# Norms and modulation split by stream and tile, squares on ScalarE, and other conditioning places in a two-block kernel

## The edit

Start: the identity, five of the vectors, and the tokens are loaded first on ScalarE's queue; the rest of the constants follows the second projection weight on SyncE's queue. Layer 0's vectors are turned and its first segment worked out before the other vectors have landed. Segments (1,2) to (1,5) move into the first attention, all six of block 2 into the second. Norms run by tile with squares on ScalarE (`square`, `start_tile`, `root_tile`, `finish_tile`), transposes and modulation by stream (`turn_half`, `modulate_stream`). The last scatter of block 1 yields the merged final and first norm of block 2, whose context tiles are normed during the experts. Post-norm gains are multiplied into the gate rows before these are broadcast. In block 2 the level mask becomes a predicated copy in place of a product and a sum, head arguments are built by ScalarE's Relu from PSUM, and both post norms take their squares from PSUM by tile and half.

```diff
-    early = [((0, 0), None), ((0, 1), (0, 0)), (None, (0, 1))]
-    first = {1: ((0, 2), None), 3: ((0, 3), None), 5: ((0, 4), (0, 3)), 7: ((0, 5), (0, 4)),
-             8: ((1, 0), None), 10: ((1, 1), (1, 0)), 11: (None, (1, 1))}
-    second = {0: ((1, 2), None), 1: ((1, 3), None), 2: ((1, 4), (1, 3)), 3: ((1, 5), (1, 4)), 4: ((2, 0), None), 5: ((2, 1), (2, 0))}
-    last = {3: ((2, 2), None), 4: ((2, 3), None), 5: ((2, 4), (2, 3)), 6: ((2, 5), None), 7: (None, (2, 4))}
+    early = [((0, 0), None), (None, (0, 0)), ((0, 1), None), (None, (0, 1))]
+    first = {0: ((0, 2), None), 1: ((0, 3), None), 2: ((0, 4), (0, 3)), 3: ((0, 5), (0, 4)), 5: ((1, 0), None), 6: ((1, 1), (1, 0)),
+             7: ((1, 2), (1, 1)), 8: ((1, 3), None), 9: ((1, 4), (1, 3)), 10: ((1, 5), None), 11: (None, (1, 4))}
+    second = {0: ((2, 0), None), 1: ((2, 1), (2, 0)), 2: ((2, 2), (2, 1)), 3: ((2, 3), None), 4: ((2, 4), (2, 3)), 5: ((2, 5), (2, 4))}
...
+            def turn_half(src, s, pool, odd):
+                if odd:
+                    pe.wait_ge(S("xn_ready"), due("xn_ready", 2))
+                for i in range(2):
+                    b = bank(pool)
+                    for j in range(2):
+                        for t in range(2):
+                            at, k = (2 * j + t) * P, 4 * i + 2 * j + odd
+                            mm = turn(b[:, at:at + P], src[:, 2 * s + t, k * P:k * P + P])
+                    mm.then_inc(S("full" + pool), 1)
...
             def mixer(l):
-                pe.wait_ge(S("xn_ready"), due("xn_ready", TILES))
-                turn_streams(xn, range(TILES))
...
+                turn_half(xn, 0, "D", 0)
+                wait_stream()
+                pe.wait_ge(S(f"slot_landed{weights[0]}"), due(f"slot_landed{weights[0]}", 16))
+                in_proj(0, 0)
+                if l:
+                    turn_half(xn, 1, "A", 1)
+                turn_half(xn, 1, "D", 0)
...
+            def start_tile(t):
+                dve.wait_ge(S("squares_ready"), due("squares_ready"))
+                dve.tensor_scalar(inv[:, t:t + 1], ss[:, t:t + 1], 1.0 / D, EPS, ALU.mult, ALU.add).then_inc(S("dve_step"), 1)
+                dve.wait_ge(S("dve_step"), due("dve_step"))
+                dve.reciprocal(inv[:, t:t + 1], inv[:, t:t + 1]).then_inc(S("inv_ready"), 1)
...
+            def finish_tile(t, dst=xn):
+                dve.wait_ge(S("rstd_ready"), due("rstd_ready"))
+                dve.tensor_scalar(dst[:, t, :], X[:, t, :], rstd[:, t:t + 1], None, ALU.mult).then_inc(S("xn_ready"), 1)
...
+            def square(dst, src, total):
+                act.activation(dst, src, ACT.Square, accum_out=total).then_inc(S("squares_ready"), 1)
...
+                def take_last_scatter():
...
+                        dve.tensor_tensor(xg_rows[:, t, :], X[:, t, :], final_gain, ALU.mult).then_inc(S("xg_gain_ready"), 1)
...
+                        dve.tensor_scalar(both[:, 0:1], sums[:, 0:1], 1.0 / D, EPS, ALU.mult, ALU.add).then_inc(S("dve_step"), 1)
+                        dve.tensor_scalar(sums[:, 2:3], both[:, 0:1], EPS, None, ALU.mult).then_inc(S("dve_step"), 1)
+                        dve.tensor_scalar(both[:, 1:2], sums[:, 1:2], 1.0 / D, sums[:, 2:3], ALU.mult, ALU.add).then_inc(S("dve_step"), 1)
+                        dve.reciprocal(both, both).then_inc(S("inv_ready"), 1)
...
-                    dst = att[:, par, :] if l == 0 else lev_tmp
-                    dve.tensor_tensor(dst.rearrange("p (n i) -> p n i", n=4), src, mask, ALU.mult).then_inc(S("freeD"), 1)
-                    if l:
-                        dve.tensor_tensor(att[:, par, :], att[:, par, :], lev_tmp, ALU.add).then_inc(S("dve_step"), 1)
+                    dst = att[:, par, :].rearrange("p (n i) -> p n i", n=4)
+                        dve.copy_predicated(dst, mask.bitcast(mybir.dt.int32).unsqueeze(1).to_broadcast([P, 4, P]), src).then_inc(S("freeD"), 1)
...
             def head_exp(h):
-                act.wait_ge(S("seg_ready"), due("seg_ready"))
-                act.activation(s[:, 0:384], s[:, 0:384], ACT.Exp).then_inc(S("act_step"), 1)
-                act.activation(s[:, 384:768], s[:, 384:768], ACT.Exp, scale=-1.0).then_inc(S("seg_exp_ready"), 1)
+                if h > 1:
+                    act.wait_ge(S("w_ready"), h - 1)
+                act.activation(s[:, 0:256], b[:, 1:257], ACT.Relu, scale=-1.0, bias=cols[:, 16 + h:17 + h]).then_inc(S("act_step"), 1)
+                act.activation(s[:, 256:384], b[:, 129:257], ACT.Relu, scale=-1.0, bias=cols[:, 96 + h:97 + h]).then_inc(S("freeA"), 1)
+                act.activation(s[:, 384:512], b[:, 0:128], ACT.Relu, bias=back_cols[:, h:h + 1]).then_inc(S("act_step"), 1)
+                act.activation(s[:, 512:768], b[:, 0:256], ACT.Relu, bias=back_cols[:, 8 + h:9 + h]).then_inc(S("freeA"), 1)
+                act.activation(s, s, ACT.Exp, scale=-1.0).then_inc(S("seg_exp_ready"), 1)
...
-            post(False)
-            gate_and_gain(1)
-            norm(xn3, range(2))
-            modulate(h3T, 5, 1)
+            for t in range(2):
+                take_y(t, 0, 0)
+                take_y(t, 1, 0)
+                add_y(t, "x2_ready")
...
-            act.dma_start(const[:, :], A["const"]).then_inc(S("const_landed"), 16)
+            act.dma_start(const[:, 0:P], A["const"][:, 0:P]).then_inc(S("ident_landed"), 16)
+            for dst, src in vec_loads[:N_VEC0]:
+                act.dma_start(dst, src).then_inc(S("vecs0_landed"), 16)
```

More of the change, by code:

```diff
@@ L601, in pe_block2 @@
                     next(own)
-                if h in LATE_STEPS[2]:
-                    mod_step(*LATE_STEPS[2][h])
-            broadcast_gate(2, 0, 1)
+            pe.wait_ge(S("post_rows_ready"), 1)
+            for g in range(2):
+                for n in range(2):
+                    q = 64 * g + 32 * n
+                    b = bank("A")
+                    pe.matmul(b[:, :], ident[q:q + 2, q:q + 1].to_broadcast([2, P]), gate_rows[q:q + 2, 2, :],
+                              start=True, stop=True).then_inc(S("fullA"), 1)
             pe.wait_ge(S("o_ready"), due("o_ready"))
@@ L659, in build, with dve_block2 @@
         ff_first = []
-        def dve_block2(dve, T, norm, modulate, add_gated, mod_step):
+        y_jobs = []
+        def dve_block2(dve, T, modulate_stream):
             due = T.step
@@ L664, in bc @@
                 return v.unsqueeze(2).to_broadcast([P, v.shape[1], n])
[L666 to L672, removed]
-            for t in range(2):
[L674 to L678, removed]
+            modulate_stream(4, 0, hT)
+            for t in range(2):
+                dve.tensor_scalar(X[:, t, :], xg_rows[:, t, :], fin[:, 12 + 2 * t:13 + 2 * t], None, ALU.mult).then_inc(S("x1_ready"), 1)
+                dve.wait_ge(S("x1_ready"), due("x1_ready"))
             def take_x(blk):
@@ L1045, in dve_block2 @@
             for t in range(2):
[L1046 to L1062, removed]
-                dve.wait_ge(S("gain_landed"), due("gain_landed", 16))
-                dve.tensor_tensor(gate3_b[:, 0, :], gate3_b[:, 0, :], gain_b, ALU.mult).then_inc(S("dve_step"), 1)
-                dve.wait_ge(S("dve_step"), due("dve_step"))
-                dve.memset(flag, 0.0).then_inc(S("gain_used"), 1)
-                dve.wait_ge(S("gain_used"), due("gain_used"))
@@ L1261, in act_block2, with square_y, root_y @@
                 act.wait_ge(S("oT2_ready_act"), due("oT2_ready_act"))
-            root(2)
-            act.wait_ge(S("gain_used"), due("gain_used"))
-            act.dma_start(gain_b, A["norm_ffn_post_2"][0].partition_broadcast(P)).then_inc(S("gain_landed"), 16)
-            norm(2)
-            modulate(h3T, 5, 1)
+            def square_y(job, t, n):
+                act.wait_ge(S("fullD"), job)
+                square(y_junk, pool_banks["D"][(job - 1) % POOL][:, :], small[:, 110 + 2 * t + n:111 + 2 * t + n])
+            def root_y(t):
+                act.wait_ge(S("inv_ready"), due("inv_ready"))
+                act.activation(small[:, 126 + t:127 + t], small[:, 118 + t:119 + t], ACT.Sqrt).then_inc(S("rstd_ready"), 1)
+                act.wait_ge(S("rstd_ready"), due("rstd_ready"))
+            for t in range(2):
+                for n in range(2):
+                    square_y(y_jobs[2 * t + n], t, n)
+                root_y(t)
+                for n in range(2):
+                    act.wait_ge(S("x2_ready"), due("x2_ready"))
+                    square(y_junk, X[:, t, n * 512:n * 512 + 512], ss[:, 2 * t + n:2 * t + n + 1])
+                root_tile(t)
+            modulate_stream(5, 0, h3T)
             for blk in range(FB):
@@ L1273, in act_block2 @@
                 act.wait_ge(S("ff_silu_ready"), due("ff_silu_ready"))
-            root(2)
+            act.activation(flag_a, zero, ACT.Sqrt).then_inc(S("act_step"), 1)
+            act.wait_ge(S("act_step"), due("act_step"))
+            for n in range(2):
+                for t in range(2):
+                    square_y(y_jobs[4 + 2 * n + t], t, n)
```

(91 more changed lines are left out.)

409 lines of the change are left out of this document (274 added, 135 removed).

## The program it belongs to

```python
def first_block(x, c, ctx, c_ctx, ...):
    for l in range(2):
        mod = silu(c) @ w_ada[l] + b_ada[l]            # six segments of 1024
        mod_c = silu(c_ctx)[None] @ w_ada[l] + b_ada[l]
        h = modulate(rms_norm(x, norm1_g[l]), sh1, sc1)
        hc = modulate(rms_norm(xc, norm1_g[l]), csh1, csc1)
        y, yc = mixer_sublayer(h, hc, ...)
        x = x + g1 * y
        x = x + g2 * expert_choice_ffn(modulate(rms_norm(x, norm2_g[l]), sh2, sc2), ...)
        # layer 0 does the same for the context xc
    return rms_norm(x, final_g)

def second_block(x, c, ctx, c_ctx, ...):
    m_lat = split(silu(c) @ w_mod + b_mod, 6); m_ctx = split(silu(c_ctx)[None] @ w_mod + b_mod, 6)
    h_lat = modulate_2(rms_norm_2(x, norm_mix_pre), m_lat[0], m_lat[1])
    h_ctx = modulate_2(rms_norm_2(ctx, norm_mix_pre), m_ctx[0], m_ctx[1])
    _, y_lat = hybrid_mixer(h_ctx, h_lat, ...)         # GLA: 4 heads, SSD: 8 heads
    x = x + m_lat[2] * rms_norm_2(y_lat, norm_mix_post)
    f = swiglu(modulate_2(rms_norm_2(x, norm_ffn_pre), m_lat[3], m_lat[4]), w_gate, w_up, w_down)
    return x + m_lat[5] * rms_norm_2(f, norm_ffn_post)

def _ssd_scan(xs, dt, a, bm, cm, s0):                  # per head
    cum = cumsum(a); seg = cum[i] - cum[j]
    lmat = exp(where(mask, seg, -inf))
    scores = einsum(cc, bc, lmat); intra = scores @ (xc * dt)
```

## Where the time went without the edit

| what | before |
|---|---|
| median of three runs | 2540.61 us (2540.58 to 2544.02) |
| profiled execution, its own time | 2538.9 us |
| its span | 2537.1 us |
| TensorE / VectorE / ScalarE busy | 2154.7 / 745.2 / 341.6 us |
| transfers, mean | 234 GB/s, 593.17 MB |
| granted TensorE clock, mean | 0.923 |
| TensorE waits for VectorE's scaled rows (L1841), three times | 48.2 us |
| TensorE's first wait, for the vector loads | 28.5 us |

### One profiled run, no edit

One profiled execution on the slowest core, in us unless ns is written; L12 is line 12 of the kernel. 1 busy time (PEld: TensorE's weight loads), 2 busy tenths in 40 slices (PEclk: granted clock), 3 DMA queues, 4 the chain that ended last, 5 costly groups with the idle time before them and its releaser, 6 DMA issues.

```text
span 2537.1 us, 20952 instructions
## 1 busy us (share of the span) xinstructions
PE 2154.7 (85%) x8394; PEld 1014.2 (40%) x8394; DVE 745.2 (29%) x1718; ACT 341.6 (13%) x696; POOL 0.2 (0%) x4
## 2 busy tenths in 40 slices
PE   4988999998889889878999788888886977759997
PEld 2444444444333323245444322222223444328863
DVE  3266010253112222236412311111115588441001
ACT  1045101112000000013301100000001232101000
POOL 0000000000000000000000000000000000000000
PEclk9999999999999999988999889999998978778999
DMA  8117222304999999922953399999993201721432
GB/s 335 68 54 285 93 80 71 115 37 170 429 428 429 429 429 425 418 86 78 346 170 137 155 429 429 428 429 429 423 419 122 100 1 67 291 90 67 154 137 75
DMA packets 106387, 593.17 MB, mean 234 GB/s; under 512 B 8139, under 2 KB 11931, under 8 KB 81587
## 3 DMA queue, kind: packets, MB, share of 16 engines
q1 hardware_dynamic: 102576, 583.42, 57.2%
q10 hardware_dynamic: 3715, 8.42, 0.9%
HBM read 590.77 MB, written 1.05 MB: 233 GB/s over the span
## 4 chain that ended last, share of the span: by engine, by line
PE 70%; DMA 15%; DVE 10%; ACT 2%; issue 2%; ACTq 1%; DVEq 0%
PE bank L1363 22%; PE bank L1660 17%; DMA weight_ring<-in_w_up_e 12%; PE bank L632 6%; PE bank L1312 4%; PE bank L408 3%; PE bank L650 3%; PE bank L1687 3%; PE bank L1329 3%; DMA arena<-in_w_up_e 2%; PE bank L1648 2%; PE bank L1531 2%; PE bank L1609 1%; PE bank L1578 1%; PE bank L1477 1%
## 5 line engine op out<-in xcount | busy, mean ns | idle before, releaser
L1660 PE MATMUL bank<-weight_ring,arena 128*64 128x512 f32 (+1 forms) x1664 | 500.9, 648 | 117.2 <-DMA weight_ring<-in_w_up_e 92.0
L1363 PE MATMUL bank<-weight_ring,arena 128*128 128x512 f32 (+1 forms) x1360 | 575.6, 585 | 7.5 <-issue 4.7
L1363 PEld LDWEIGHTS bank<-weight_ring,arena 128*128 128x128 f32 x1360 | 259.1, 191 | 320.0 <-issue 312.8
L1660 PEld LDWEIGHTS bank<-weight_ring,arena 128*64 128x64 f32 (+1 forms) x1664 | 143.7, 134 | 382.1 <-issue 374.2
L1312 PE MATMUL bank<-const,arena 128*128 128x128 f32 (+4 forms) x824 | 128.0, 311 | 103.8 <-DVE arena L1841 48.2
L1660 PE MATMUL bank<-arena 128*64 128x512 f32 (+1 forms) x384 | 185.0, 638 | 19.6 <-DMA weight_ring<-in_w_up_e 13.5
L1687 PE MATMUL bank<-weight_ring,arena 128*64 128x512 f32 (+1 forms) x800 | 177.8, 593 | 0.9 <-DMA weight_ring<-in_w_down_e 0.9
L1312 PEld LDWEIGHTS bank<-const,arena 128*128 128x128 f32 (+4 forms) x824 | 111.1, 181 | 155.5 <-issue 70.4
L632 PE MATMUL bank<-arena,weight_ring 128*128 128x256 f32 x704 | 154.0, 382 | 1.0 <-DVE small L1889 1.0
L2518 ACT ACTIVATE arena<-bank 64x512 f32<-64x512 f32 (+1 forms) x64 | 37.7, 589 | 827.5 <-PE bank L1660 827.4
L632 PEld LDWEIGHTS bank<-arena,weight_ring 128*128 128x128 f32 x704 | 135.0, 192 | 20.0 <-DVE small L1889 1.4
(11 more groups left out here) (340 smaller groups left out, 1568.2 us busy)
## 6 DMA issues: line engine op xcount, KB each, us to landing
weight_ring<-in_w_gate_e SPq DMA_DIRECT2D x52, 2048.0 KB, 15.7
weight_ring<-in_w_up_e SPq DMA_DIRECT2D x52, 2048.0 KB, 12.3
weight_ring<-in_w_down_e SPq DMA_DIRECT2D x50, 2048.0 KB, 12.4
weight_ring<-in_w_ada SPq DMA_DIRECT2D x24, 2048.0 KB, 10.3
weight_ring<-in_w_in SPq DMA_DIRECT2D x23, 2048.0 KB, 8.1
arena<-in_w_down_e SPq DMA_DIRECT2D x14, 2048.0 KB, 14.2
arena<-in_w_gate_e SPq DMA_DIRECT2D x12, 2048.0 KB, 16.1
arena<-in_w_up_e SPq DMA_DIRECT2D x12, 2048.0 KB, 15.6
```

The source lines that it names most:

```text
L1363: mm = pe.matmul(b[:, 0:c1 - c0], lhs[:, k, t * P:t * P + P], slot_view(r)[:, k, c0:c1], start=(k == 0), stop=(k == ks - 1))
L1660: mm = pe.matmul(banks_[n][c:c + R, :], xgT[:, KH * half + k, e, 0:R], wide(r)[:, k, n * 512:n * 512 + 512], start=(half == 0 and k == 0), ...
```

## Measured

The edit saved 3.4% of the run time.

The changed kernel took 2454.19 us (median of four runs, 2449.76 to 2457.4) against 2540.6 us before: ratio 0.9658, 95% interval 0.9642 to 0.9675, so 3.4% faster. The profiled executions differ by 2537.1 - 2447.8 = 89.3 us of span, 2447.8 us being the span after (2449.76 us by its own time, the fastest of the four).

What follows compares the result with a forecast made beforehand. Outside the two expert stages, bound by weight loads, TensorE was taken as the bound, standing still during serial norms and scan work on VectorE. 109 us off and 18 on make 91 less, discounted by 6: 2456 us, range 2430 to 2484.

Steps and rivals of the forecast that it cites:

- discount: Whole kernel: 6 us taken back from the summed gain of 91 us, for waits that reappear on ScalarE.
- the mixer's close: Block 2, between the last scan head and the output projection, 22.6 us before: 10 us off.
- start, before the first projection: 54.5 us before; identity and five vectors land first, conditioning starts with its weights, 10 MB need about 24 us: 15 off.
- four segments more in the first attention: Four conditioning segments move into the 103.6 us first attention, about 5.5 us of TensorE each: 18 us added.
- entry of layer 1: Block 1's second entry, 19.5 us with four norms in a row; two tiles now normed behind the scatter: 13 us off.
- entry of block 2: 31.1 us with three norms in series; one merged norm of two tiles is left: 19 us off.
- one pass of two off each scan level: Block 2's scan levels lose one of two VectorE passes: 5 us off, an estimate.
- last scan heads without segments: Block 2, 49.1 us after head 2: segments filling TensorE and transfers go, head arguments move to ScalarE: 30 us off.
- between projection and feed-forward: Block 2's norms between projection and feed-forward, 21.6 us before: 10 us off.
- tail: The kernel's last stretch, 13.6 us before: 7 us off.

## Looking back

### Why the prediction held, and which of its terms did not

The forecast was 2456 us, made of nine terms and a discount; 2454.2 us was measured. The direction and the places of the gain were right. That the sum came within 2 us is in part luck: the first attention cost 8 us less than forecast and the last heads gained 4 more, the start, the two entries and the levels gained 11 less, and these misses cancel. The main cause of the outcome: the change removes stretches in which TensorE stood still behind work done one after the other on VectorE and ScalarE. TensorE was busy for 2154.7 us before and 2146.5 after, and stood still for 382.4 and 301.3: 81.1 of the 89.3 us of span. With the places of the conditioning segments and the scan heads' arguments changed alone the kernel took 2515.4 us, which is 25 of the 86 us between the medians; the other 61 us come with the norms, the first loads, the level masks and the mixer's close.

| term of the forecast | forecast | measured in the traces |
|---|---|---|
| start, before the first projection | -15 | -11.5 |
| four segments more in the first attention | +18 | +9.8 |
| entry of layer 1 | -13 | -10.9 |
| entry of block 2 | -19 | -15.8 |
| one pass of two off each scan level | -5 | -2.9 |
| last scan heads without segments | -30 | -34.2 |
| the mixer's close | -10 | -10.8 |
| between projection and feed-forward | -10 | -9.9 |
| tail | -7 | -7.4 |
| lost again | +6 | +4.3 (the rest to 89.3) |

**The scan heads: the size was nearly right, a part of the reason was not.** The forecast took off 30 us because the conditioning segments filled TensorE and the transfers in the 49.1 us of the last scan heads. Neither was full in the sense of a limit. With a quarter of these loads left in (205 GB/s in place of 361) the kernel took 2539.86 us against 2539.56, no difference. TensorE was busy for 34.8 of the 49.1 us. What took the time is a chain across two engines that both work in order: a segment on TensorE (5.94 us), its two row sums on VectorE (0.69 each), then VectorE's weights for the next head (2.72), then that head's matmuls (1.97), 12 us a head. From the end of the projection ahead of them to the last head's matmuls, these heads took 47.7 us before and 17.0 after; with the segments moved out of the kernel before and nothing else changed they took 19.7 us, and the kernel 2519.24 us. The rest of the 34.2 us is a segment's turn of 3.5 us behind the last head.

**VectorE's arguments were worth something in the last heads only then.** The forecast's term also counted that ScalarE takes over the heads' arguments. With this alone changed in the kernel before, its time stayed within the noise (ratio 0.9996, 0.9984 to 1.0008): the last heads took 47.8 us in place of 47.7, because VectorE made the arguments beside a segment, and only the part of the scan ahead of them fell, from 43.2 to 41.7. In the changed kernel, put back on VectorE, they lengthen the last heads from 17.0 to 19.7 us and the part ahead of them from 41.2 to 43.3. The forecast's single term for both hid that a part of the second gain hangs on the first.

**The first attention cost about half of its price.** The forecast took 5.5 us of TensorE for each of four more segments, 22 us, and put 18 of them on the path. The stretch grew by 9.8 us, from 103.4 to 113.2 between the same two points. The four segments took 17.4 us of TensorE (13.3 more in its matmuls of segments, 4.1 more in those that turn their rows into columns), but the other matmuls of the stretch took 4.6 us less (63.8 to 59.2) at a granted clock of 0.97 in place of 0.91, and TensorE's idle time fell from 14.5 to 12.0 us. With the segments moved alone the stretch also took 113.2 us, at a clock of 0.93 and with 8.7 us of idle time. So the step that failed is that this work would lie on the path almost whole. In the changed kernel the stretch carries 332 GB/s in place of 208, and TensorE waits there for segment weights, 7.5 us in all:

```profile
PE bank L1340 <- DMA weight_ring<-in_w_ada: 7.5, 4, 3.3
```

**The start gained less than its term.** The forecast set about 24 us for 10 MB of loads ahead of the first projection and took 15 us off; 11.5 came. Two slots (4 MB) are enough for the first segment. They landed only at 19.8 us, with the tokens coming beside them on the other queue; the context tokens landed at 19.2. That the tokens held the weights back was not tried. The Trainium skill ("DMA: Bandwidth & Descriptors", "Queues, rings and completion order") says that each DMA engine takes turns between the queues packet by packet; that both streams land together agrees, single packets are not seen here. Behind the weights the steps stand in series, by the timeline:

```profile
19.81 5.19 PE L1340 MATMUL bank<-weight_ring,silu_c 128*32 128x512 f32 x32 [10.74 <-DMA weight_ring<-in_w_ada]
...
26.73 1.94 PE L1356 MATMUL bank<-const,gate_rows 34*128 34x2 f32 x16 [1.23 <-DVE small L1925]
...
31.10 4.67 PE L1340 MATMUL bank<-weight_ring,silu_c 128*32 128x512 f32 x32
...
37.51 1.94 PE L1356 MATMUL bank<-const,gate_rows 34*128 34x2 f32 x16 [1.74 <-DVE small L1925]
...
43.03 9.01 PE L1374 MATMUL bank<-weight_ring,arena 128*128 128x512 f32 x16 [2.27 <-DVE small L2192]
```

Two segments with their turns, TensorE's transposes of the tokens and the modulation take 23.2 us from the landing to the first projection. The forecast's 39.5 us to the first projection left 15.5 us for this chain behind its 24 us of loads: the loads came sooner, and the chain was mis-sized.

**The two entries gained, but ScalarE was not free.** The forecast took 13 us off the entry of layer 1 and 19 off that of block 2; 10.9 and 15.8 came. It counted three norms in series at block 2's entry; the trace before shows two, one over two tiles and one over four, with ScalarE's roots at 1920.07 and 1930.02 us. At that entry in the changed kernel tile 0 was complete at 1902.7 us; its squares began 3.3 us later:

```profile
1902.66 0.06 DVE L2349 MEMSET small<- 128x1 f32 x1
...
1903.08 1.16 ACT L2620 ACTIVATE arena<-bank,mod_cols 128x256 f32<-128x256 f32 x2
...
1904.49 1.28 ACT L2736 ACT_TABLE_LOAD   x1
...
1905.79 0.20 ACT L2736 ACTIVATE small<-small 128x1 f32<-128x1 f32 x1
1906.02 1.06 ACT L2627 ACTIVATE arena<-x_tokens 128x1024 f32<-128x1024 f32 x1
...
1913.24 3.68 PE L1323 MATMUL bank<-const,arena 128*128 128x128 f32 x16 [9.73 <-DVE arena L2366]
```

ScalarE was still modulating the context's columns and then loaded its table, and TensorE waited 9.7 us for VectorE's scaled rows. The late start is about the 3.2 us by which this term fell short; that it would go with another order on ScalarE was not tried. The Trainium skill ("ScalarE: Activation LUTs", "What ACT_TABLE_LOAD costs") gives the load about 1283 ns, which agrees with the row's 1.28 us; of the further drain of about 1380 ns that it names nothing shows here, the next activation starting at 1905.79 us, 0.02 us behind the load, and the measurement decides.

**The order of the norms, more than the engine of the squares, made the gain of the entries.** With 14 of the row squares put back on VectorE, still by tile and in the same places, the kernel took 2459.0 us, the entry of layer 1 became 2.6 us longer and that of block 2 1.9 us, of 10.9 and 15.8 gained. What is left for the rest is that tiles are normed behind the scatter, that the context's two tiles are normed earlier, that two norms became one, and that only the latent tokens are transposed and modulated ahead of the projection (17 matmuls in place of 32 in the entry of layer 1). These four were not taken apart.

**A scan level's predicated copy costs about as much as the product did.** Before, a level's mask was one product from PSUM and one sum, after it is one predicated copy (VectorE's groups of instructions, before and after):

```profile
L868 DVE TENSOR_TENSOR arena<-arena 128x512 f32<-128x512 f32 x14 | 9.7, 692 | 0.5
L865 DVE TENSOR_TENSOR arena<-bank,const 128x512 f32<-128x512 f32 x14 | 9.7, 691 | 0.5
```

```profile
L866 DVE COPY_PREDICATED arena<-const,bank 128x512 f32<-128x512 int32 x14 | 10.2, 730 | 0.5
```

9.2 us of VectorE's work went (9.7 + 9.7 - 10.2). TensorE was busy for 46.1 of the 52.3 us of the levels before and for 46.3 of 49.4 after, so no more than the 6.2 us of TensorE's waits could go there without shorter matmuls, and the 5 us of the forecast became 2.9.

**A load left the path in the mixer's close.** The forecast took 10 us off this stretch between the last scan head and the output projection, without naming a load; 10.8 came. Before, VectorE waited there for the gain row of the post norm, which was loaded only then (its load was issued at 2231.61 us), and multiplied it into the gate, while TensorE stood still until VectorE was through:

```profile
2235.27 1.23 DVE L1064 TENSOR_TENSOR arena<-arena 128x1024 f32<-128x1024 f32 x1 [3.75 <-DMA arena<-in_norm_mix_post]
```

The 3.75 us of waiting and the 1.23 us of the product are gone from this stretch after, where nothing is loaded (0 GB/s). The rest of it, the stretch ahead of the feed-forward and the tail shrank as VectorE's busy time fell from 13.7, 17.9 and 8.5 us to 5.6, 6.2 and 2.6; which part of the new post norms did how much was not tried.

**What was lost again is for the most part transposes that moved.** The forecast kept 6 us for new waits on ScalarE. The measured terms exceed the whole by 4.3 us, and the projections of the two layers took 2.8 and 1.7 us more (82.7 to 85.5 us, 57.0 to 58.7). The other stretches outside the terms changed by at most 2.0 us each, both ways, and cancel. Transposes of the context's rows, 8 in layer 0 and 16 in layer 1, which stood ahead of these projections before, now stand inside them:

```profile
51.88 1.04 PE L1323 MATMUL bank<-const,arena 128*128 128x128 f32 x8
...
1109.28 1.91 PE L1323 MATMUL bank<-const,arena 128*128 128x128 f32 x16
```

So 1.9 of the 10.9 us at the entry of layer 1 were moved and not saved. In layer 0 the granted clock of the projection was besides 0.98 in place of 1.00, and its first 16 matmuls took 9.01 us, 563 ns each, where the 512 of the gated projections took 219.94 us before, 430 ns each: 2.1 us. The wait on ScalarE that the forecast feared stands in the entry of block 2.

### What to carry to other kernels

When a filler task stands between two steps that hand work back and forth between engines, count the whole circle (filler, its follow-up on the other engine, the step itself) and not the filler's busy time: here 5.9 us of filler made a 12 us circle. A part of a change that moves work off an engine pays next to nothing while something longer stands beside it, so price the parts in the order in which they uncover each other. The norms between the matmul stages here got shorter by their order, tile by tile and stream by stream, and by merging two of them; which engine squares the rows mattered far less (2.6 of 10.9 us and 1.9 of 15.8), and the engine that takes the squares over must be free at that moment.

### What the runs showed of the hardware that was not expected

- The time of one conditioning segment, 32 matmuls of the same shape, was 3.64 us in one head step and 5.94 in another of the kernel before; the granted clock over those heads was 0.75, with TensorE busy for 34.8 of 49.1 us and idle 3 to 4 us ahead of each head's matmuls. In the first attention after the change, where the clock was 0.97, all ten took 3.64 us.
- Cutting the transfers of a stretch from 361 to 205 GB/s, by loading a quarter of the segments' weights, changed it from 49.1 to 48.0 us and the kernel's time not at all, although its DMA share had been 0.95: here a nearly full DMA row was no limit.
- The first attention took 113.2 us in the changed kernel and 116.6 and 116.7 us in two versions of it that leave this stretch alone (the scan heads' arguments, or the squares of the norms, back on VectorE). Both of these wait less for segment weights (5.8 us in place of 7.5); their TensorE is busy for 106.5 and 106.6 us in place of 101.2, at a granted clock of 0.91 in place of 0.97. With the squares put back, the stretch runs in step with the changed kernel's for 94 us, up to the last segment but one, ahead of which TensorE stood still for 3.4 and 3.3 us; the last part then takes 26.5 us at 0.74 in place of 23.0 at 1.00. Why the clock fell in one and not in the other is open.
